# Attention's second product turned round: features on the partitions, the normaliser made by ScalarE

### Which function is being tuned?

```python
def attn_probs(s, sink):
    if sink is None:
        return jax.nn.softmax(s, axis=-1)
    m = jnp.maximum(jnp.max(s, -1, keepdims=True), sink)
    e = jnp.exp(s - m)
    return e / (jnp.sum(e, -1, keepdims=True) + jnp.exp(sink - m))

def attend_blocks(q, k, v, sink):            # full attention; swa_banded is the same over a band
    def one(qblk):
        s = jnp.einsum('bqkgd,bmkd->bkgqm', qblk, k).astype(F32)
        p = attn_probs(s, sink)
        return jnp.einsum('bkgqm,bmkd->bqkgd', p.astype(v.dtype), v)
...
def mix_latent(h, cache, p):
    ya, _, _ = mlstm_bidir(aq, ak, av, ao, ai, af, st_f, st_b, p)
    yb = attend_blocks(qB, ...)
    yc = swa_banded(qC, ...)
    yd = hyena_mixer(du, p)
    return jnp.concatenate([ya, yb, yc, yd], -1) @ p['w_out'], None
```

### What was edited?

In `pv` the values are now stationary and P moves. The value tile of a key tile is 192 columns wide: 64 values of head group 0, 64 ones, 64 values of head group 1. The 128 columns taken for a head are its values beside the ones, so the product (128 x 512 queries) holds the 64 features on one half of the partitions and the sum, repeated 64 times, on the other half. A new step `rn` comes behind the unit after the last of a head and half: ScalarE takes the logarithm of the sums (plus the sink's term for windowed attention) into `rb`, with the partitions changed over, then the exponential of minus that, and VectorE multiplies the features by it straight into `ymix`. The transposes, `yt` and the copies are gone. Heads go 0, 2, 1, 3, `v1` lies over a tile that the recurrence reads until its end and so waits for it, and some buffers have other places.

```diff
@@ units
-                for h in range(4):
+                for h in (0, 2, 1, 3):
@@ mixer_steps
-            if n >= 3 and U[n - 3][1] == 3 and U[n - 3][5]:
-                out.append(("ty", U[n - 3][0], U[n - 3][2]))
+            if n and U[n - 1][5]:
+                out.append(("rn", n - 1, 0))
...
@@ pe_mix
                 for kt, lo, hi, off in pieces:
-                    for qt in range(lo // 128, hi // 128):
-                        o = off + qt * 128 - lo
-                        y = PE.mm(pb[:, qt * 65:qt * 65 + 65], a["PT"][:, x % 4, o:o + 128], a["v%d" % g][:, kt, hh // 2, 0:65],
-                                  first and qt == 0, last and (kt, qt) == (pieces[-1][0], hi // 128 - 1))
+                    y = PE.mm(pb[:, lo:hi], a["v%d" % g][:, kt, hh // 2 * 64:hh // 2 * 64 + 128], a["PT"][:, x % 4, off:off + hi - lo],
+                              first, last and kt == pieces[-1][0])
                 y.then_inc(*self.done("pe_pv", (l, x)))
-            elif kind == "ty":
-                pb = B["ty", l, x, i] = take(("dve_ya2", (l, x, i)))
-                PE.wait_ge(*self.upto("dve_yo", (l, x, 3, i)))
-                pv = pb[:].bitcast(BF16)
-                for f in range(2):
-                    for qt in range(4):
-                        y = PE.tr(pv[:, f * 512 + qt * 128:f * 512 + qt * 128 + 128], a["yt"][:, i, qt, f * 128:f * 128 + 128], self.ident_bf[:])
-                y.then_inc(*self.done("pe_ty2", (l, x, i)))
@@ act_mix
+            elif kind == "rn":
+                g, hh, c, pieces, first, last = U[x]
+                v = hh // 2 * 64
+                o, rb = B["o", l, g, hh, c], a["rb"][v:v + 64, :]
+                if seen[v]:
+                    ACT.wait_ge(*self.upto("dve_yo", (l, seen[v][-1])))
+                seen[v].append(x)
+                ACT.wait_ge(*self.upto("pe_pv", (l, x)))
+                if g:
+                    ACT.act(rb, o[64 - v:128 - v, :], AF.Ln, bias=a["es"][64 - v:128 - v, hh:hh + 1]).then_inc(*self.done("act_rd1", (l, x)))
+                else:
+                    ACT.act(rb, o[64 - v:128 - v, :], AF.Ln).then_inc(*self.done("act_rd1", (l, x)))
+                ACT.wait_ge(*self.upto("act_rd1", (l, x)))
+                ACT.act(rb, rb, AF.Exp, scale=-1.0).then_inc(*self.done("act_rd2", (l, x)))
@@ dve_mix
-            elif kind == "pv":
...
-                    DVE.rec(rd, o[:, :, 64]).then_inc(*self.done("dve_rd2", (l, k)))
...
-                DVE.tt(a["yt"][:, c, :, hh * 64:hh * 64 + 64], o[:, :, 0:64], rd.unsqueeze(2).to_broadcast([128, 4, 64]), ALU.mult
-                       ).then_inc(*self.done("dve_yo", (l, g, hh, c)))
-            elif kind == "ty":
-                DVE.wait_ge(*self.upto("pe_ty2", (l, x, i)))
-                DVE.cp(self.ymix[:, 2 + 2 * x:4 + 2 * x, CH(i)], B["ty", l, x, i][:].bitcast(BF16).rearrange("p (a b) -> p a b", a=2)
-                       ).then_inc(*self.done("dve_ya2", (l, x, i)))
+            elif kind == "rn":
+                g, hh, c, pieces, first, last = U[x]
+                v, y = hh // 2 * 64, hh % 2 * 64
+                DVE.wait_ge(*self.upto("act_rd2", (l, x)))
+                DVE.tt(self.ymix[y:y + 64, 2 + 2 * g + hh // 2, CH(c)], B["o", l, g, hh, c][v:v + 64, :], a["rb"][v:v + 64, :], ALU.mult
+                       ).then_inc(*self.done("dve_yo", (l, x)))
@@ pool_mix, ctx
-            POOL.memset(v[:, 2:10, :, 64:65], 1.0).then_inc(*self.done("pool_a0", (l, g)))
+            if g:
+                self.after(POOL, ("pool_kw", (l, 0, 7)), ("pool_kw", (l, 1, 7)))
+            POOL.memset(v[:, 2:10, 64:128], 1.0).then_inc(*self.done("pool_a0", (l, g)))
```

More of the change, by code:

```diff
@@ L240, in declare @@
         for nm, shp in (("ropeCS", [128, 2 * T]), ("gmQ", [64, 2, T]), ("gmK", [64, 1280]), ("dftF", [3, 128, 4096]), ("dftG", [4, 128, 3072]),
-                        ("C0", [NL, 2, 128, 2, 65]), ("ckT", [NL, 2, 128, 256]), ("cv", [NL, 2, 128, 2, 2, 65])):
+                        ("C0", [NL, 2, 128, 2, 65]), ("ckT", [NL, 2, 128, 256]), ("cv", [NL, 2, 128, 2, 192])):
             d[nm] = inp(nm, shp)
@@ L311, in declare @@
         g0 = 16384
-        m0 = at(g0, (a, "q0", [128, 4, T], BF16), (a, "k0", [128, 2, 1280], BF16), (a, "v0", [128, 10, 2, 65], BF16),
-                (a, "PT", [128, 4, 512], BF16), (a, "yt", [128, 2, 4, 256], BF16))
+        m0 = at(g0, (a, "q0", [128, 4, T], BF16), (a, "k0", [128, 2, 1280], BF16), (a, "v0", [128, 10, 192], BF16),
+                (a, "PT", [128, 4, 512], BF16), (a, "rb", [128, 512], F32))
         at(m0, (m, "aqT", [128, 2, T], BF16), (m, "ktok", [128, 8, 256], BF16), (m, "qs", [128, 2, 2, T], BF16), (m, "akp", [128, 4, T], BF16),
@@ L317, in declare @@
            (m, "wkl", [128, 8, 8], F32), (m, "wkm", [128, 8, 8], F32), (m, "dec", [128, 8, 4], F32), (m, "e0", [128, 2, 2], F32),
-           (m, "mst", [128, 64], F32), (m, "scl", [128, 16], F32), (a, "rd", [128, 2, 4], F32), (a, "es", [128, 4], F32))
+           (m, "mst", [128, 64], F32), (m, "scl", [128, 16], F32), (a, "es", [128, 4], F32))
         m["call"] = m["wkall"] = m["wkl"]
@@ L327, in declare @@
         at(8192, (m, "hf", [128, 8, 256], F32))
-        at(m0 - 8192, (a, "t10", [128, 2, 512], F32), (a, "tb0", [128, 2, 512], F32))
+        at(4096, (a, "tb0", [128, 2, 512], F32))
+        at(m0 - 6144, (a, "t10", [128, 2, 512], F32))
         at(qs0, (a, "cs0", [128, 2, T], F32))
         at(r0, (m, "snap", [128, 2, 2, 65], F32), (m, "sq1", [128, 2, 256], F32), (m, "dsm", [128, 2, 8], F32), (m, "ssn", [128, 2, 4], F32))
-        at(qs0, (a, "k1", [128, 2, 1280], BF16), (a, "v1", [128, 10, 2, 65], BF16))
+        at(qs0, (a, "k1", [128, 2, 1280], BF16))
+        at(m0 + 4096, (a, "v1", [128, 10, 192], BF16))
         at(akp0, (a, "q1", [128, 4, T], BF16))
@@ L336, in declare @@
         at(m0, (a, "kout1", [128, T], F32))
-        at(g0, (h, "x0", [128, 2, T], F32), (h, "vt", [128, T], F32))
-        at(m0, (h, "zf", [128, 2, T], F32))
+        at(g0, (h, "x0", [128, 2, T], F32), (h, "vt", [128, T], F32), (h, "zf1", [128, T], F32))
+        at(m0, (h, "zf0", [128, T], F32))
         at(va0, (h, "zbf", [128, 2, T], BF16))
@@ L802, in mixer_steps @@
                     out.append(x)
-        return out + [("ty", 1, 1)] + [x for x in hy if x] + [("hG", 0, 0), ("hG", 0, 1), ("hG", 1, 0), ("hG", 1, 1)]
+        return out + [("rn", len(U) - 1, 0)] + [x for x in hy if x] + [("hG", 0, 0), ("hG", 0, 1), ("hG", 1, 0), ("hG", 1, 1)]
     def ring(self, name, banks, *freed):
@@ L973, in pe_mix @@
                 if first:
-                    B["o", l, g, hh, c] = self.ring("acc", (6, 7), ("dve_yo", (l, g, hh, c)))
+                    B["o", l, g, hh, c] = self.ring("acc", (6, 7), ("dve_yo", (l, x + (9, 4)[g])))
                 pb = B["o", l, g, hh, c]
@@ L1036, in act_mix @@
         ACT, m, a, h, d = self.ACT, self.m, self.a, self.h, self.d
+        seen = {0: [], 64: []}
         B, U, lp = self.mx_bank, self.units(), self.d["s_lp"]
@@ L1162, in act_mix @@
                 b0 = B["hu", l, x, i]
-                dst = (h["x0"][:, x, :], h["zf"][:, x, :], h["vt"])[i]
+                dst = (h["x0"][:, x, :], h["zf%d" % x], h["vt"])[i]
                 cw = self.CV + tile * 4
@@ L1173, in act_mix @@
                 ACT.wait_ge(*self.upto("dve_z", (l, x)))
-                ACT.act(h["zbf"][:, x, :], h["zf"][:, x, :], AF.Copy).then_inc(*self.done("act_zb", (l, x)))
+                ACT.act(h["zbf"][:, x, :], h["zf%d" % x], AF.Copy).then_inc(*self.done("act_zb", (l, x)))
             elif kind == "hF":
@@ L1391, in dve_mix @@
                 v = B["v", l, i][:, 0:256].rearrange("p (g a b) -> p g a b", g=2, a=2)
-                DVE.cp(a["v0"][:, 2 + i, :, 0:64], v[:, 0, :, :])
+                DVE.cp(a["v0"].rearrange("p t (x b) -> p t x b", b=64)[:, 2 + i, 0:3:2, :], v[:, 0, :, :])
                 DVE.cp(a["v1s"][:, i, :, :], v[:, 1, :, :]).then_inc(*self.done("dve_vp", (l, i)))
-            elif kind == "pv":
+            elif kind == "rn":
                 g, hh, c, pieces, first, last = U[x]
[L1396 to L1402, removed]
-                    DVE.rec(rd, o[:, :, 64]).then_inc(*self.done("dve_rd2", (l, k)))
[L1404 to L1411, removed]
-                DVE.tt(a["yt"][:, c, :, hh * 64:hh * 64 + 64], o[:, :, 0:64], rd.unsqueeze(2).to_broadcast([128, 4, 64]), ALU.mult
-                       ).then_inc(*self.done("dve_yo", (l, g, hh, c)))
-            elif kind == "ty":
-                DVE.wait_ge(*self.upto("pe_ty2", (l, x, i)))
-                DVE.cp(self.ymix[:, 2 + 2 * x:4 + 2 * x, CH(i)], B["ty", l, x, i][:].bitcast(BF16).rearrange("p (a b) -> p a b", a=2)
-                       ).then_inc(*self.done("dve_ya2", (l, x, i)))
@@ L1419, in dve_mix @@
+                v, y = hh // 2 * 64, hh % 2 * 64
+                DVE.wait_ge(*self.upto("act_rd2", (l, x)))
+                DVE.tt(self.ymix[y:y + 64, 2 + 2 * g + hh // 2, CH(c)], B["o", l, g, hh, c][v:v + 64, :], a["rb"][v:v + 64, :], ALU.mult
```

(23 more changed lines are left out.)

### What does the profiler show before the change?

How to read it: one execution, slowest core, us unless ns; L and a number is a source line. 1 busy time by engine, 2 the same in 40 slices (tenths; PEclk the granted TensorE clock), 3 DMA queues, 4 the chain that set the end, 5 groups by cost and what they waited for, 6 DMA issues and landing times.

```text
span 1640.7 us, 26111 instructions; the slowest of 8 cores (1630.7 to 1640.7 us)
## 1 busy us (share of the span) xinstructions
PE 1510.6 (92%) x9224; PEld 750.8 (46%) x9224; DVE 594.2 (36%) x1198; ACT 585.4 (36%) x1061; POOL 213.8 (13%) x347
## 2 busy tenths in 40 slices
PE   4899999997877999999999999999877789999996
PEld 1344444455634444444444444446443444444443
DVE  4331111546746443112142111134675555311113
ACT  3341111756744343111151111166675343411114
POOL 1100000313440010000100000022244001000000
PEclk9899999988999999999999999999898999999998
DMA  9988508209753489972396763530303358832032
GB/s 191 197 151 154 100 8 138 51 14 174 125 96 55 88 139 168 173 134 54 55 168 121 135 122 66 84 70 14 94 8 60 59 103 137 154 71 36 1 53 103
DMA packets 31209, 161.02 MB, mean 98 GB/s; under 512 B 3659, under 2 KB 7371, under 8 KB 17260
## 3 DMA queue, kind: packets, MB, share of 16 engines
q0 software_dynamic: 23664, 141.71, 50.2%
q1 hardware_dynamic: 7420, 17.65, 3.3%
HBM read 289.49 MB, written 9.45 MB: 182 GB/s over the span
## 4 chain that ended last, share of the span: by engine, by line
PE 78%; DVE 6%; issue 5%; DMA 5%; ACT 3%; POOL 1%; DVEq 0%; ACTq 0%; POOLq 0%; SPq 0%
PE ps L71 78%; DMA sb_slot<-w_ada 3%; DVE sb_arena L80 2%; ACT sb_arena L77 2%; DVE sb_arena L90 1%; DMA sb_xT<-xT 1%; ACT sb_hT L77 1%; DVE sb_f32s L80 1%; DVE sb_Clo L80 1%; POOL sb_arena L80 1%; PE ps L74 1%; DMA sb_arena<-w_gu 1%; ACT sb_rstd L77 0%; DVE sb_arena L96 0%; DVE sb_arena L93 0%
## 5 line engine op out<-in xcount | busy, mean ns | idle before, releaser
L71 PE MATMUL ps<-sb_hT,sb_slot 128*128 128x512 bf16 x2368 | 537.6, 386 | 10.3 <-ACT sb_arena L77 3.2
L77 ACT ACTIVATE sb_arena<-ps 128x512 bf16<-128x512 f32 (+4 forms) x540 | 284.2, 557 | 555.2 <-PE ps L71 553.8
L71 PE MATMUL ps<-sb_arena 128*128 128x65 bf16 (+4 forms) x2380 | 378.4, 304 | 43.0 <-ACT sb_arena L77 19.5
L71 PEld LDWEIGHTS ps<-sb_hT,sb_slot 128*128 128x128 bf16 x2368 | 231.2, 99 | 294.3 <-issue 36.6
L80 DVE TENSOR_TENSOR sb_arena<-sb_arena,ps 128x512 bf16<-128x512 f32 (+1 forms) x208 | 125.8, 606 | 476.7 <-PE ps L71 461.8
L71 PEld LDWEIGHTS ps<-sb_arena 128*128 128x128 bf16 (+1 forms) x2380 | 192.0, 102 | 224.1 <-issue 74.7
L71 PE MATMUL ps<-sb_hT,sb_arena 128*128 128x512 bf16 x1152 | 252.6, 381 | 2.4 <-DMA sb_arena<-w_gu 2.4
L77 ACT ACTIVATE sb_sqb<-sb_xT 128x512 bf16<-128x512 f32 x112 | 68.8, 625 | 314.7 <-DVE sb_xT L90 308.4
L71 PEld LDWEIGHTS ps<-sb_hT,sb_arena 128*128 128x128 bf16 x1152 | 112.2, 98 | 137.4 <-issue 5.3
L90 DVE SCALAR_TENSOR_TENSOR sb_xT<-ps,sb_Gcoef,sb_xT 128x512 f32<-128x512 f32 x96 | 72.1, 751 | 277.2 <-PE ps L71 277.2
L71 PE MATMUL ps<-sb_arena,sb_slot 128*128 128x512 bf16 x652 | 148.2, 379 | 3.8 <-DVE sb_arena L80 3.8
(11 more groups left out here) (111 smaller groups left out, 874.3 us busy)
## 6 DMA issues: line engine op xcount, KB each, us to landing
sb_slot<-w_ada POOLq DMA_DIRECT2D x26, 1024.0 KB, 11.7
sb_slot<-w_gu POOLq DMA_DIRECT2D x26, 1024.0 KB, 17.6
sb_arena<-w_gu POOLq DMA_DIRECT2D x18, 1024.0 KB, 22.8
sb_arena<-w_down POOLq DMA_DIRECT2D x23, 704.0 KB, 6.6
sb_arena<-w_ada POOLq DMA_DIRECT2D x10, 1024.0 KB, 15.5
sb_slot<-w_in POOLq DMA_DIRECT2D x8, 1024.0 KB, 18.7
sb_slot<-w_down POOLq DMA_DIRECT2D x9, 704.0 KB, 8.2
sb_slot<-dftF POOLq DMA_DIRECT2D x6, 1024.0 KB, 14.2
```

Source lines behind the costliest of these rows:

```text
L71: return BLANK if self.e is None else self.e.matmul(out, lhsT=lhsT, rhs=rhs, start=start, stop=stop)
L77: return BLANK if self.e is None else self.e.activation(out=out, in_=in_, func=func, bias=bias, scale=scale)
```

### How long did it take before?

| | us |
|---|---|
| median of 3 runs | 1639.63 (1638.03 to 1639.89) |
| the profiled execution | 1641.83 |
| its span, slowest core | 1640.7 |
| all cores' spans | 1630.7 to 1640.7 |
| PE busy | 1510.6 (92%) |
| DVE busy | 594.2 (36%) |
| ACT busy | 585.4 (36%) |
| POOL busy | 213.8 (13%) |

### What did the forecast say?

TensorE (92% busy) was taken to set the kernel's time, though the recurrence's chain holds it back in full attention. 17 us saved less 10 given back made 7 us faster, 1633 us, range 1622 to 1643.

### Faster or slower?

New time over old: 0.9976, so close to no change.

The changed kernel takes 1636.64 us (median of 20 runs, the kernel before 1639.76 beside it). The ratio is 0.9976, with a 95% interval of 0.9967 to 0.9985: about 3.9 us faster, between 2.5 and 5.4. The ratios in this document compare only executions in which neither die ran at a lower clock, so they differ a little from the ratio of two medians. The forecast was 1633 us with a range of 1622 to 1643.

What follows compares the result with a forecast made beforehand.

Steps and rivals of the forecast that it cites:

- The step on the second product: Attention in both mixers: 512-column products replace 65-column ones, 36.3 us for 48.0 in full attention, 17.3 for 22.8 in windowed.
- The step on the transposes: Attention in both mixers: half of the 128 transposes go, saving 5.9 us of TensorE busy time.
- The step on what full attention absorbs: Full attention, second mixer cited: the recurrence's chain holds TensorE back, so about 7.5 of 13 us saved count.
- The step on ScalarE's pairs: 32 pairs, 38 us of ScalarE time, mostly idle time; cost 5 us at windowed attention's start, about 5 in the recurrence.

### Why was the prediction right, and where it was not?

**The main cause.** The change takes away the waits that stood ahead of the attention's transposes, and pays with a logarithm and an exponential on ScalarE for each head and half. Taking only the transposes out of the kernel before makes it 22 us faster (ratio 0.9865, 0.9842 to 0.9887); leaving the 32 pairs out of the changed kernel takes it from 0.9976 to 0.9879 of the time before (0.9853 to 0.9904), 16 us. The turned product alone costs about 2 us, if anything (1.0013, 0.9998 to 1.0028). The three make the measured result: 2 - 22 + 16 = -4 us, against -3.9 measured. The terms of the transposes and of the pairs are known to some 4 us either way and that of the product to 2.5 (estimates from the intervals), so the close match is in part luck. The changed kernel without the pairs is 20 us faster than the kernel before, which is the 22 of the transposes less the 2 of the product: the new order of the heads and the moved buffers have no price that can be seen.

**Direction and size.** 7 us faster was forecast, 3.9 measured, inside the range of 1622 to 1643. The direction was right, but by terms that were wrong and offset each other: 17 us saved in all less 10 given back was the sum, with most of the saving put on the product; about 20 saved, all of it by the transposes, less 16 given back was measured. That the sum came near is luck.

**The step on the second product failed.** It took 75 ns for each 65-column product, which is the group's busy time over its count (70.8 / 944), and 227 ns for one of 512 columns, and so had TensorE save 17 us on the product. A short run's busy time is mostly the time from its first start to its modelled end. From start to start, four 65-column products take 0.13 us (33 ns each) and the 512-column one 0.22 us: the turned product is 0.09 us dearer a unit, that is for a head, half of the queries and one key tile. In the windowed stage, at the same granted clock of 1.00, it adds 2.9 us of TensorE time a layer (61.3 against 58.4, one core). Turned by itself it made the kernel no faster. The Trainium skill, in "TensorE: Matmul & The Clock Gate", section "Back-to-back issue gap", gives N / 2.4 + 2.5 ns for an isolated product, which would be an estimate of 30 ns for 65 columns and 216 ns for 512. The trace agrees with that formula, though its products follow one another: 33 ns, and 216 ns from start to start (16 products in 3.62 us, of which the last takes 0.38). The same section gives about 131 ns for 512 columns in a running stream; the trace does not show that, and the measured 216 ns decides.

**The step on the transposes was mis-sized.** They were counted at their busy time, 5.9 us. Their row in the profile before also showed 25.0 us of idle time ahead of all 128 transposes of the kernel, and that was the term: without the 64 of attention 22 us go. In the second windowed stage of one core TensorE waited 4.6 us for a PSUM bank that a convolution's result still held, 0.9 us behind a convolution once more, and 2.0 us for the scaling; the other cores and the first layer show about the same (7.3 to 7.5 us in all, each stage). The granted clock over that stage was 0.96 and became 1.00 once the transposes were gone (0.97 to 1.00 in the first layer); behind the 4.6 us gap alone it was 0.50, the 1.2 GHz level. Moved ahead of the convolution, the transposes lost the wait for the bank but gained others for the scaling, and only 3 us came of it.

**The step on what full attention absorbs was right in kind, and too small.** The recurrence's chain of VectorE, GpSimd and ScalarE steps was said to absorb a part of a change in TensorE's work. It absorbed all that can be seen: with the product turned alone, TensorE had some 7 us more work in the full attention of each layer (0.09 x 80 units), 4.5 and 4.1 of them within the recurrence. The recurrence took 96.4 and 92.8 us against 96.9 and 93.4, and what is left of the mixer beside the windowed stage 58.7 and 59.3 against 57.9 and 58.9. In the recurrence TensorE's idle time fell by 1.7 and 1.9 us, and its granted clock rose from 0.89 to 0.92 and from 0.90 to 0.93 (means over eight cores). The forecast left the clock out.

**The step on ScalarE's pairs was right in place for the recurrence, but left out windowed attention behind its start.** Their own time, 40.5 us, was forecast at 38. They were said to give back 10 us, half at the start of windowed attention and half in the recurrence, and to fall in ScalarE's idle time elsewhere; they gave back 16. By the stages of the changed kernel with and without them, 6.8 us of that lie in the two recurrences, 3.7 between the recurrence and the first convolution, where windowed attention starts, and 5.6 in the windowed stages behind it, which the forecast had at nothing. With the pairs left out of full attention only, the kernel was 7 us faster than the changed one (0.9933 against 0.9976), and the first layer's recurrence took 97.8 us in place of 104.6. What such a pair does shows in the timeline of the changed kernel, core 3 in the first recurrence, first ScalarE, then VectorE, then TensorE:

```profile
400.45 2.31 ACT L77 ACTIVATE sb_arena<-ps 128x512 bf16<-128x512 f32 x4 [1.33 <-PE ps L71]
402.85 0.63 ACT L77 ACTIVATE sb_arena<-sb_arena 64x512 f32<-64x512 f32 x1
403.50 1.30 ACT L77 ACTIVATE sb_Cb<-sb_Clo 64x130 bf16<-64x130 f32 x4
...
403.58 0.69 DVE L80 TENSOR_TENSOR sb_arena<-ps,sb_arena 64x512 bf16<-64x512 f32 x1 [1.51 <-ACT sb_arena L77]
404.31 0.16 DVE L87 TENSOR_SCALAR sb_arena<-ps 128x4 f32<-128x4 f32 x1
...
405.69 0.38 PE L71 MATMUL ps<-sb_arena,sb_packb 128*128 128x512 bf16 x1 [2.46 <-DVE sb_arena L87]
```

The state copies stand behind the pair on ScalarE. VectorE waits 1.51 us for the pair with the recurrence's denominator behind it, and TensorE waits 2.46 us for that. Without the pairs the wait ahead of the same product is 0.98 us:

```profile
409.79 0.38 PE L71 MATMUL ps<-sb_arena,sb_packb 128*128 128x512 bf16 x1 [0.98 <-DVE sb_arena L87]
```

**What stays open.** How the pairs' cost divides between ScalarE's own time and VectorE's waiting. Moving the multiplication two units later cut that waiting from 44.4 to 8.1 us, and the first recurrence won only 1.8 us of 6.3, which speaks for ScalarE's own time. But the late multiplication made TensorE wait 5.2 us in a windowed stage of one core and the kernel 11 us slower, so it doesn't part the two cleanly.

Open too is what sets the clock in the two recurrences. The second one hardly pays for the pairs (91.8 us against 91.3 without them) where the first pays 6.3, and the traces show a difference beside it. Core 0, first recurrence and then the second, each with the pairs and then without (length, busy time of PE, PEld, DVE, ACT and POOL, granted clock, DMA share, GB/s):

```profile
341.97:447.83 105.86, 85.66 (x717) 51.13 (x728) 62.48 (x186) 68.44 (x146) 29.21 (x52) 0.89 0.59 114
341.92:441.05 99.13, 81.87 (x733) 48.77 (x733) 63.53 (x188) 63.18 (x139) 29.35 (x53) 0.93 0.64 118
1133.28:1225.67 92.39, 73.51 (x522) 41.91 (x530) 61.60 (x180) 65.32 (x142) 25.44 (x45) 0.96 0.19 51
1121.09:1211.83 90.74, 76.83 (x529) 42.05 (x529) 61.91 (x180) 60.91 (x135) 25.38 (x45) 0.92 0.23 52
```

The pairs add idle time of TensorE in both layers, 2.9 us in the first and 3.3 in the second as means over the eight cores. But with the pairs the granted clock is lower in the first (0.88 against 0.91) and higher in the second (0.97 against 0.93). So the idle time was paid for in both, and in the second the clock gave it back. No run changes the clock alone.

**ScalarE's tables were no cost.** The kernel has 20 table loads of 25.7 us before and after. The Trainium skill says in "ScalarE: Activation LUTs", section "Table sets: the hidden batching unit", that one set holds both the logarithm and the exponential; the trace agrees, with no load added by 32 pairs.

### What carries over to other kernels?

Price a short instruction of TensorE by the distance between starts in a steady sequence, not by its group's busy time over the count; and read the idle time ahead of a group as a part of its price, above all where it shares PSUM banks with a slow reader. When work moves from TensorE to an engine that feeds it, ask what stands behind it in that engine's queue: here 40 us of work on ScalarE, which was busy 36% of the time, cost 16 us. Two changes that each look like a gain are best measured apart; here the gain was in the transposes alone, and the turned product brought nothing but the layout that made them needless.

### What was not expected of the hardware?

- Four products of 65 columns, each with 128 stationary columns of its own, followed each other at 33 ns, 0.51 ns a column, where products of 512 columns came at 216 ns, 0.42 ns a column. The weight loads between them did not show as a cost of their own.
- A wait can cost twice. Behind a gap of 4.58 us the granted clock was 0.50, and the 16 products of 512 columns that followed the transposes took 4.46 us, the next 16 took 3.62. Over the whole windowed stage of core 3 the clock was 0.96 with 14.5 us of idle time and 1.00 with 7.9 us (no transposes). The sum of idle time alone does not tell it: with the multiplication later it was 0.93 with 10.4 us.
- An additional 7 us of TensorE work in the full attention of each layer cost nothing that can be seen, while some 5 us of ScalarE work in the recurrence (4 pairs of 1.2 us in each layer) cost 6.3 us in the first layer and 0.5 in the second.
